# The first fifty microseconds of an eight-core decoder block: weight blocks ahead of the constants, a gated row tile, and an earlier place for five squares

## What was changed

- Weight queue: `cbf` and `ident16` are no longer issued in the step `start`. They are issued in the step `xscale` of tile 0, behind a wait for `n_xn` of 1. The two DMAs of block 0 are then the first of the queue.
- Because `cbf` now lands later, PE's `normed` and `spread` and DVE's `spread` and `smat` wait for it.
- Row queue: the third row tile (tile 2) waits for weight block 0 to land (`gate` has the entry 2: 0), and no longer for row tile 0.
- `begin`: the steps S and T of tiles 2 to 6 stand earlier among the matmuls, and some X move. From tile 7's norm on the pattern is as before.

```
-    gate = {4: 1, 6: 2}
+    gate = {2: 0, 4: 1, 6: 2}
...
-    begin = '0,0 X1 1,0 S2 0,1 1,1 T2 X2 S3 2,0 2,1 T3 0,2 X3 S4 1,2 2,2 3,0 T4 3,1 X4 S5 3,2 4,0 T5 S6 4,1'
+    begin = 'S2 0,0 X1 1,0 T2 0,1 S3 1,1 X2 T3 2,0 2,1 S4 X3 0,2 1,2 T4 2,2 3,0 S5 X4 3,1 3,2 T5 4,0 S6 4,1'
     for t in range(5, 16):
         begin += ' X%d %d,2 %d,0 T%d S%d %d,1' % (t, t - 1, t, t + 1, t + 2, t)
...
                     q.wait_ge(H['square'], u.r + 1)
+                    q.wait_ge(H['cbf'], 16)
...
                     q.wait_ge(H['wsplit'], 1)
+                    q.wait_ge(H['cbf'], 16)
...
+                    q.wait_ge(H['cbf'], 16)
                     q.wait_ge(H['spread'], w.n + 1)
...
+                    q.wait_ge(H['cbf'], 16)
                     q.wait_ge(H['signs'], 1)
...
-                if kind == 'start':
+                if kind == 'xscale' and p[0] == 0:
+                    q.wait_ge(H['n_xn'], 1)
                     e.dma_start(out=cbf, in_=c_bf).then_inc(SEM['cbf'], 16)
                     e.dma_start(out=ident16, in_=c_bf[:, 0:128]).then_inc(SEM['ident16'], 16)
...
                     q.wait_ge(H['n_xn'], i - 2)
-                    if i == 2:
-                        q.wait_ge(H['x0'], 16)
                     if blk is not None:
                         q.wait_ge(H['w%d' % o.slot_of[blk]], o.landed[blk])
```

## What the kernel has to compute

```
def reference(x, norm1_g, w_in, ...):
    h = _rmsnorm(x, norm1_g[l])
    proj = h @ w_in[l]                       # (B,S,D_IN)
    q, k, v, q_i, k_i, w_i, u_b, v_b, g_a, g_b = _split_cols(proj)
    ...
    out_a = _sparse_attention(q, k, v, q_i, k_i, w_i, rel_bias)
    out_b = _chunked_sgu(gelu(u_b), gelu(v_b), ...)
    merged = sigmoid(g_a) * (out_a @ w_proj_a) + sigmoid(g_b) * (out_b @ w_proj_b)
    x = x + merged @ w_out
    h = _rmsnorm(x, norm2_g)
    x = x + (silu(h @ w_ffn_gate) * (h @ w_ffn_up)) @ w_ffn_down
```

## Baseline

| | us |
|---|---|
| median of 3 runs | 2020.07 |
| lowest | 2019.82 |
| profiled execution, its own time | 2016.94 |
| its span on the slowest core (core 3) | 2015.3 |
| spans of the 8 cores | 2005.4 to 2015.3 |
| PE busy on core 3 | 1964.7 (97%) |
| DVE, ACT, POOL busy | 1007.9, 635.7, 133.0 |

### One profiled run, no edit

One profiled execution on the slowest core, in us unless ns is written; L12 is line 12 of the kernel. 1 busy time (PEld: TensorE's weight loads), 2 busy tenths in 40 slices (PEclk: granted clock), 3 DMA queues, 4 the chain that ended last, 5 costly groups with the idle time before them and its releaser, 6 DMA issues.

```text
span 2015.3 us, 32698 instructions; the slowest of 8 cores (2005.4 to 2015.3 us)
## 1 busy us (share of the span) xinstructions
PE 1964.7 (97%) x11814; PEld 1037.4 (51%) x11814; DVE 1007.9 (50%) x1788; ACT 635.7 (32%) x1130; POOL 133.0 (7%) x254
## 2 busy tenths in 40 slices
PE   5999999999999999999999999999999999999999
PEld 4895444334445555854458854444444444444444
DVE  2532212678788876026552465533554355533553
ACT  3643564879676653240000521100111001100110
POOL 0010001010000000000000000000000000000000
PEclk9999999999999999999999999999999999999999
DMA  8651238654344455943998344345443444435445
GB/s 192 184 109 23 43 90 133 120 105 81 89 116 105 106 131 133 223 76 49 248 227 212 71 84 84 74 81 97 79 90 63 86 88 92 80 71 102 73 89 179
DMA packets 77820, 220.62 MB, mean 109 GB/s; under 512 B 15376, under 2 KB 18080, under 8 KB 73440
## 3 DMA queue, kind: packets, MB, share of 16 engines
q0 software_dynamic: 36000, 137.37, 38.9%
q1 hardware_dynamic: 41488, 81.11, 12.4%
q10 hardware_dynamic: 176, 0.04, 0.0%
HBM read 327.26 MB, written 29.88 MB: 177 GB/s over the span
## 4 chain that ended last, share of the span: by engine, by line
PE 91%; DMA 4%; ACT 2%; DVE 2%; issue 1%; POOL 0%; ACTq 0%; DVEq 0%; POOLq 0%; SPq 0%
PE ps L1344 42%; PE ps L1366 25%; PE ps L1379 15%; PE ps L1439 2%; DMA arena<-w_in 2%; PE ps L1484 2%; PE ps L1470 2%; PE ps L1451 1%; PE ps L1411 1%; DMA gscr<-arena 1%; DMA arena<-w_out 1%; DVE arena L1735 1%; PE ps L1395 1%; ACT arena L1535 1%; DMA arena<-escr 0%
## 5 line engine op out<-in xcount | busy, mean ns | idle before, releaser
L1344 PE MATMUL ps<-arena 128*128 128x512 bf16 (+3 forms) x5568 | 987.9, 332 | 16.6 <-DMA arena<-w_in 9.5
L1344 PEld LDWEIGHTS ps<-arena 128*128 128x128 bf16 (+2 forms) x5568 | 532.2, 98 | 373.5 <-issue 48.0
L1366 PE MATMUL ps<-arena 128*128 128x512 f16 x2352 | 508.5, 379 | 1.2 <-DVE arena L2000 1.2
L1366 PEld LDWEIGHTS ps<-arena 128*128 128x128 f16 x2352 | 230.0, 98 | 278.9 <-issue 1.6
L1379 PE MATMUL ps<-arena 128*128 128x512 bf16 x1408 | 304.5, 379 | 1.8 <-DVE arena L2049 1.8
L1379 PEld LDWEIGHTS ps<-arena 128*128 128x128 bf16 x1408 | 137.7, 98 | 168.1 <-issue 2.3
L2056 DVE TENSOR_TENSOR arena<-arena,ps 128x512 f32<-128x512 f32 x128 | 87.1, 686 | 212.3 <-PE ps L1379 212.3
L1840 DVE TENSOR_SCALAR_CACHE_REDUCE arena<-arena 128x2048 bf16<-128x2048 f32 (+6 forms) x112 | 172.6, 1541 | 5.6 <-DVE arena L1843 0.5
L1597 ACT ACTIVATE arena<-ps,arena 128x512 bf16<-128x512 f32 (+1 forms) x272 | 159.9, 661 | 25.7 <-PE ps L1439 24.2
L1694 ACT ACTIVATE arena<-arena 128x512 f32<-128x512 f32 x63 | 39.7, 630 | 272.8 <-DVE arena L2026 150.6
L1681 ACT ACTIVATE arena<-ps 128x512 f32<-128x512 f32 x42 | 25.1, 598 | 316.0 <-PE ps L1366 316.0
(11 more groups left out here) (145 smaller groups left out, 1283.5 us busy)
## 6 DMA issues: line engine op xcount, KB each, us to landing
arena<-w_in POOLq DMA_DIRECT2D x96, 512.0 KB, 8.7
arena<-w_gate POOLq DMA_DIRECT2D x44, 512.0 KB, 7.5
arena<-w_up POOLq DMA_DIRECT2D x44, 512.0 KB, 10.1
arena<-x_perm SPq DMA_DIRECT2D x16, 1024.0 KB, 7.0
gscr<-arena SPq DMA_DIRECT2D x64, 256.0 KB, 3.8
arena<-gscr SPq DMA_DIRECT2D x64, 256.0 KB, 8.4
arena<-w_down POOLq DMA_DIRECT2D x16, 1024.0 KB, 8.3
arena<-x_perm SPq DMA_DIRECT2D x32, 256.0 KB, 15.4
```

Source lines behind the costliest of these rows:

```text
L1344: ins = e.matmul(out, lhs(c), rhs(c), start=(c == 0), stop=(c == u.mms - 1))
L1366: ins = e.matmul(psb[u.bank], lhs[:, c, :], rhs[:, c, :], start=(first and c == 0), stop=(c == 7), skip_group_check=not first)
```

## Expected

TensorE (PE) was taken as the bound, 91% of the chain of waits. 8.0 us won at the first matmul, 9.3 lost by 1,0, 4.5 + 0.5 back: 3.7 off 2020.07, about 2016.4, range 2011 to 2022.

## Measured

The kernel needs nearly the same time, 0.2% less.

The changed kernel's median is 2015.32 us in 22 runs (lowest 2011.7); the kernel before, run beside it, has 2018.94 in 22 runs. The ratio of the two, from which disturbed runs are left out, is 0.998 with a 95% interval of 0.9972 to 0.9988: 4.0 us faster, between 2.4 and 5.7. Forecast were 3.7 us and 2016.4.

A forecast was written before the change was run, and what follows sets the result against it.

The forecast's parts named there:

- First matmul at 18.5, released by a copy: Head of the kernel: block 0 lands at 17.9, so the first matmul starts 8.0 us sooner, no longer released by a weight.
- Tile 2 lands 11.6 behind its issue: Row queue: tile 2, issued at 18.0 with weight blocks 1 and 2 in flight, takes 11.6 us and lands at 29.6.
- quick tile: Rival at tile 2's load: it takes only 5.8 us, gain 9.5 us, time 2010.6; chance 0.2.
- late block: Rival at block 0's load: landing as late as 25.0 makes the kernel 3.4 us slower, 2023.5; chance 0.12.
- wait for block 2: Sign against the forecast: PE waiting for weight block 2 near 48 us would show it wrong.
- 1,0 at 33.7 behind a 10 us wait, 1.3 later than before: Matmuls behind tile 1's transposes: PE waits nearly 10 us, and they start at 33.7 where before they started at 32.38.
- From there to tile 5: Stretch from 1,0 to tile 5's transposes: 48 matmuls in 7.7, tile 2's transposes at 41.4; 4.5 + 0.5 us come back.
- The constants behind block 4, covered: Weight queue: constants issued at about 106 us, first read some 60 us later, so the four added waits cost nothing.
- S3 to S6 and T2 to T6 moved up. Here the time is won.: Squares and scalings of early tiles placed earlier: from 1,0 to tile 5 this brings back 4.5 + 0.5 us.
- 4.5 + 0.5 us: Term of the sum: time won back between the start of 1,0 and tile 5, the 0.5 being a PE gap removed.
- This is the step that turns the first gain into a new wait.: Square of tile 2 ahead of 0,0 on ACT: PE waits nearly 10 us and 1,0 starts 1.3 us later.
- The rule weighed in the prediction: DMA rule, 2.0 us plus bytes at 436 GB/s: 4.4 us per row tile, gain 10.9, time 2009.2; not the forecast.

The follow-up runs named there:

- C: Edit: constants issued late. Alone against the kernel before: tile 5's transposes at 66.35 us (before 65.92), ratio 1.0002.
- G: Edit: tile 2 gated by block 0. Alone against the kernel before: tile 5's transposes at 63.70 us (before 65.92), ratio 0.9964.
- late_s2: Changed kernel with only the square of tile 2 put back behind 1,0 on ACT: tile 5's transposes at 62.75 us, ratio to before 0.9971.
- consts_only: Kernel before with only the constants issued late, old order, no gate: tile 5's transposes at 66.35 us, ratio to before 1.0002.
- gate_only: Kernel before with only tile 2 gated by block 0: tile 5's transposes at 63.70 us, ratio to before 0.9964.
- old_order: Changed kernel with the old string begin, constants late and gate kept: tile 5's transposes at 62.44 us, ratio to before 0.9983.
- gate_undone: Changed kernel with tile 2 waiting for tile 0's landing again, not block 0's: tile 5's transposes at 58.07 us, ratio to before 0.9946.
- O: Edit: new order in begin. Alone against the kernel before: tile 5's transposes at 59.23 us (before 65.92), ratio 0.996.
- hold_w2: Changed kernel with block 2 issued when 3 tiles are scaled, not 1: tile 5's transposes at 62.29 us, ratio to before 0.9948.
- x2_at_start: Changed kernel with tile 2 issued at once, waiting for neither block 0 nor tile 0: tile 5's transposes at 57.77 us, ratio to before 0.9948.
- no_gate_late_s2: Changed kernel without the gate on tile 2 and with its square behind 1,0: tile 5's transposes at 59.44 us, ratio to before 0.9928.

## Afterwards

### Why the prediction was right, and where it was not

- **First matmul at 18.5, released by a copy**: 18.50 on core 3. Block 0 was taken at 15.8 behind its issue; measured 15.6. Not foreseen: on cores 0, 1 and 4 the first transposes waited for the identity `ident_a` (below), and the mean over the cores is 19.16.
- **Tile 2 lands 11.6 behind its issue**: 11.4. The quick tile and the late block are both out. No wait for block 2 appeared either.
- **1,0 at 33.7 behind a 10 us wait, 1.3 later than before**: 33.48, 10.02, 1.10 on core 3. In the mean of the cores it is 2.4 later (34.14 against 31.76).
- **From there to tile 5**: forecast 41.4 for tile 2's transposes, measured 40.25, as the 48 matmuls took 6.93 and not 7.7. This is the clock, and it differs between cores: in the same place they took 6.76 to 8.07. Core 3 gained 5.2 in all where 3.7 was forecast, the mean of the cores 3.3. The steps were worked out for core 3 alone, which gained 1.5 more than they say; that the whole kernel came within 0.3 of the 3.7 is in part luck.
- **The constants behind block 4, covered**: issued at 104.06, landed 6.8 later, first read at 163.3.
- **Where it failed: "S3 to S6 and T2 to T6 moved up. Here the time is won."** The 4.5 + 0.5 us that this step adds to the sum are no gain of the order; the sum was right because it was made for all edits together. With C and G in place the old order reaches tile 5 at 62.44, the new one at 62.59. I had compared PE's work behind 1,0 in both kernels, and left out that the old order, with the tile's square behind 1,0, would have started 1,0 at 25 and not at 33.7. The new order starts 1,0 9 us later and just makes up for it.
- **"This is the step that turns the first gain into a new wait."** Half right. The square of tile 2 ahead of 0,0 makes PE wait, but taking it away (late_s2) brought nothing, as tiles 2 and 3 come no sooner. What the new order loses, it loses by the gate: 4.5 us (62.59 against 58.07).

**What the eight combinations show.** The single edits sum to 0.4 - 2.2 - 6.7 = -8.5 us, all three together give -3.3. The landings, in the mean of the 8 cores, show what is traded:

| kernel | edits | block 0 | block 1 | tile 2 | tile 3 |
|---|---|---|---|---|---|
| before | none | 25.8 | 32.2 | 20.2 | 27.1 |
| consts_only | C | 19.2 | 32.0 | 25.1 | 31.8 |
| gate_only | G | 20.5 | 28.3 | 32.3 | 38.9 |
| old_order | C G | 19.0 | 26.8 | 30.9 | 37.6 |
| gate_undone | C O | 19.2 | 31.8 | 25.1 | 31.5 |
| changed | C G O | 18.4 | 26.1 | 30.0 | 36.3 |

Moving the constants does not empty the line: block 0 comes 6.6 sooner, tiles 2 and 3 come 4.8 and 4.7 later, and block 1 stays where it was (consts_only against before). Beside late constants the gate brings block 1 more than 5 us sooner and makes tiles 2 and 3 some 5 to 6 later. With the old order that is a gain (2.2 alone, 3.9 beside C), because there tile 2 is scaled behind 0,1 and 1,1: what this order needs first is block 1, and tile 2 may come late. With the new order it is a loss of 4.5 to 5.7, because the new order is the very thing that needs tile 2 early. From 18.5 to 40.2 us the DMA engines are busy all the time (share 1.01 in both stretches above), and blocks 0 and 1 and tiles 0 to 3 all have to come in. On core 3 the last of these landed at 35.9 in the changed kernel (tile 3), at 32.1 in gate_undone (block 1), at 32.8 before (block 1). The first of these is late in part because block 2 goes ahead as well: it was issued at 16.1, and without it tile 3 was there at 31.5 (hold_w2). A gate chooses who is last; the order of the engines decides whether that one is needed.

**The rule weighed in the prediction.** A row tile took 11.4 beside the weights, and PE's waits followed that. Later on core 3, with the weight queue quiet, row tiles took 4.8 to 5.0 in the changed kernel and mostly 5.5 to 5.8 before. The estimate of 4.4 for one from the Trainium skill, page "DMA: Bandwidth & Descriptors", section "Anatomy of one DMA — SWDGE (gpsimd) path", is near the lower of these; its rule is stated for DMAs that GpSimd issues, and the row tiles are issued by SyncE. The trace does not bear it out for a tile among other transfers.

**What the totals add.** The ratios are coarse: the intervals of the experiments are 0.35 to 1.3% wide, and the head's differences are at most 0.4%. gate_undone (0.9946, at most 0.9965) lies clear of the changed kernel (at least 0.9972), as do x2_at_start and no_gate_late_s2. A finer figure is the mean of the 8 core spans, over all executions that a ratio uses. Against before it fell by 8.2 us with O alone, 9.9 with C O, 4.2 with C G, 4.6 with G, 2.5 with G O and 0 with C (each give or take 1 to 2 us, the last 3). So the whole kernel bears out what tile 5 shows on the gate: beside the new order it takes back 5.7 of 8.2.

**What stays open.** The small differences rest on the milestone alone, among them what C is worth beside O and whether the order gains or loses beside G. Which part of tile 2's 11.4 us is queue latency and which is sharing, hold_w2 shows only in part (9.7 without block 2, with block 1 still beside it).

**The version to keep** is gate_undone: constants late and new order, without the gate. It is 0.9946 of before, 10.9 us, and 7.9 of them show at tile 5. x2_at_start is the same within what was measured; no_gate_late_s2 has the lowest ratio (0.9928), but an interval that includes the other two, and reaches tile 5 1.4 later.

### What to carry to other kernels

Where the start of a kernel is bound by transfers, ask for each load which engine step needs it and when, before one load is held back for another: the gate and the early square were each a gain alone and worked against each other. A wait of 10 us on the busiest engine is worth nothing to remove if the next input lands no sooner. And a gain forecast from a combined sum doesn't tell which edit makes it; only the edits one by one do.

### What the runs showed of the hardware that was not expected

A small transfer can take as long as the large ones beside it. The identity `ident_a` (32 KB, on ACT's queue, issued at 1.5) landed 11.5 behind its issue before and 12.9 in the changed kernel, though nothing of it was touched; weights now run beside it in place of the constants. On core 3 of the changed kernel it landed at 14.4, between tile 1 (1 MB, 14.2) and the first half of block 0 (14.8). On core 0 it set the start of the first transposes, at 16.27 against 15.49 before:

```profile
16.27 1.86 PE L1412 MATMUL ps<-arena 128*128 128x128 bf16 x16 [3.85 <-DMA arena<-c_id]
...
19.72 3.57 PE L1344 MATMUL ps<-arena 128*128 128x256 bf16 x16 [1.59 <-ACT arena L1566]
```

Tile 0 had the opposite luck on core 3: it landed 5.9 behind its issue, 7.7 before; in the mean of the cores it was 6.6 and 6.5. And the clock behind a wait is not a fixed price: the 48 matmuls behind the 10 us wait took between 6.76 us (core 2) and 8.07 us (core 0) in one execution, where 5.40 is the time at 2.4 GHz.
